# Weight slabs read in rows of two pieces of 4096 bytes

## The diff under test

The transfer of a slab names a largest last dimension of SK * W * 2 = 4096 bytes. A row of 8192 bytes is then described as two pieces of 4096 bytes, and a slab of 128 rows as 256 pieces. Buffers, waits, the order of the slabs, the layout in memory and all other transfers stay.

```diff
@@ def load(s):
                 k = RAW_SLOT[s]
-                sp.dma_start(raw[k][:].rearrange("p k n -> p (k n)"), I["w"][s]).then_inc(raw_ld[k], 16)
+                sp.dma_start(raw[k][:].rearrange("p k n -> p (k n)"), I["w"][s], max_dma_last_dim=SK * W * 2).then_inc(raw_ld[k], 16)
```

## What the kernel has to compute

```python
def mixer(h, ...):                        # h: (B, S, 2048)
    q_f, k_f, v_f, log_f, q_d, k_d, v_d = project_in(h, w_in, b_forget)   # w_in (2048, 7688)
    o_fox = fox attention over 8 heads (samples: 2048 cached tokens, paged)
    o_dil = dilated window attention, 3 groups of 4 heads
    gates = sigmoid(h @ w_gate + b_gate)                                  # w_gate (2048, 4096)
    g_fox, g_dil = split(gates, 2)
    return (g_fox * (o_fox @ w_o_fox) + g_dil * (o_dil @ w_o_dil)) @ w_out

x = x + rmsnorm(mixer(rmsnorm(x, g_pre_mix)), g_post_mix)
x = x + rmsnorm(swiglu(rmsnorm(x, g_pre_ffn), w_gate_up, w_down), g_post_ffn)
# w_gate_up (2048, 11264), w_down (5632, 2048)
```

## Baseline

| | us |
|---|---|
| median of 3 runs | 974.76 |
| lowest and highest | 974.03, 978.19 |
| span of the profiled execution (core 0, the slowest of 8) | 998.9 |
| spans of the cores in it | 972.9 to 998.9 |
| TensorE matmul busy | 740.6 (74%) |
| VectorE, ScalarE, GpSimd busy | 206.0, 167.7, 110.4 |
| DMA data in all | 307.66 MB, mean 308 GB/s |
| chain that ended last | DMA 63%, TensorE 29% |

### Profiler output for the unedited kernel

How to read it: one execution, slowest core, us unless ns; L and a number is a source line. 1 busy time by engine, 2 the same in 40 slices (tenths; PEclk the granted TensorE clock), 3 DMA queues, 4 the chain that set the end, 5 groups by cost and what they waited for, 6 DMA issues and landing times.

```text
span 998.9 us, 10521 instructions; the slowest of 8 cores (972.9 to 998.9 us)
## 1 busy us (share of the span) xinstructions
PE 740.6 (74%) x4484; PEld 339.2 (34%) x4484; DVE 206.0 (21%) x292; ACT 167.7 (17%) x268; POOL 110.4 (11%) x128
## 2 busy tenths in 40 slices
PE   2699799999989897895766566666666666666664
PEld 0124676776676565563211121111111111111110
DVE  2732333224243222220111021111111111000001
ACT  0512222123232221220211121000000000000010
POOL 2731031003401022000040100000000000000000
PEclk9779788888999898999899689999999999999999
DMA  9999587986999999999899999999999999999994
GB/s 280 335 265 332 155 280 234 302 264 232 267 332 301 324 303 312 318 324 323 296 336 336 284 339 333 343 333 342 336 339 336 335 344 331 345 336 339 337 338 177
DMA packets 49416, 307.66 MB, mean 308 GB/s; under 512 B 7269, under 2 KB 7509, under 8 KB 16533
## 3 DMA queue, kind: packets, MB, share of 16 engines
q1 hardware_dynamic: 38650, 271.23, 81.6%
q0 software_dynamic: 8160, 24.84, 8.5%
q10 hardware_dynamic: 2560, 10.91, 3.4%
HBM read 298.52 MB, written 12.63 MB: 311 GB/s over the span
## 4 chain that ended last, share of the span: by engine, by line
DMA 63%; PE 29%; DVE 2%; ACT 2%; POOL 2%; issue 1%; SPq 1%; DVEq 0%; ACTq 0%
DMA raw<-in_w 53%; PE ps L890 10%; PE ps L875 4%; DMA kv<-in_cache_fox_v,idx 3%; PE ps L877 3%; PE ps L876 3%; DMA x_ctx<-in_x_ctx 2%; DMA gates<-in_b_gate 2%; DMA kv<-in_win_k 2%; PE ps L899 1%; PE ps L993 1%; PE ps L997 1%; PE ps L1013 1%; DMA out_kv_own<-v_own 1%; DVE sums_ctx L1546 1%
## 5 line engine op out<-in xcount | busy, mean ns | idle before, releaser
L890 PE MATMUL ps<-raw,m_st 128*40 128x512 f32 x832 | 207.1, 623 | 114.4 <-DMA raw<-in_w 111.6
L890 PE MATMUL ps<-raw,h_own 128*40 128x512 f32 x544 | 153.9, 693 | 32.6 <-DMA raw<-in_w 14.7
L890 PEld LDWEIGHTS ps<-raw,m_st 128*40 128x40 f32 x832 | 46.8, 120 | 264.6 <-DMA raw<-in_w 135.9
L890 PE MATMUL ps<-raw,hid_st 128*40 128x512 f32 x352 | 85.9, 610 | 48.1 <-DMA raw<-in_w 46.7
L875 PE MATMUL ps<-h_ctx_hi,hi 128*128 128x264 f32 x384 | 117.5, 306 | 0.0
L877 PE MATMUL ps<-h_ctx_hi,lo 128*128 128x264 f32 x384 | 114.8, 299 | 0.0
L876 PE MATMUL ps<-h_ctx_lo,hi 128*128 128x264 f32 x384 | 114.7, 299 | 0.0
L875 PEld LDWEIGHTS ps<-h_ctx_hi,hi 128*128 128x128 f32 x384 | 79.4, 207 | 4.1 <-issue 4.1
L876 PEld LDWEIGHTS ps<-h_ctx_lo,hi 128*128 128x128 f32 x384 | 79.6, 207 | 0.0
L877 PEld LDWEIGHTS ps<-h_ctx_hi,lo 128*128 128x128 f32 x384 | 79.3, 206 | 0.0
L1520 DVE TENSOR_TENSOR lo<-raw,hi 128x1024 fp32r<-128x1024 f32 x48 | 56.6, 1220 | 83.3 <-ACT hi L1220 83.3
(11 more groups left out here) (284 smaller groups left out, 552.7 us busy)
## 6 DMA issues: line engine op xcount, KB each, us to landing
raw<-in_w SPq DMA_DIRECT2D x252, 1024.0 KB, 32.5
kv<-in_win_k POOLq DMA_DIRECT2D x6, 512.0 KB, 18.8
kv<-in_win_v POOLq DMA_DIRECT2D x6, 512.0 KB, 13.2
out_win_k<-kv ACTq DMA_DIRECT2D x6, 448.0 KB, 9.7
out_win_v<-kv ACTq DMA_DIRECT2D x6, 448.0 KB, 10.8
x_ctx<-in_x_ctx SPq DMA_DIRECT2D x1, 2112.0 KB, 21.5
out_win_k<-in_win_k ACTq DMA_DIRECT2D x4, 512.0 KB, 10.0
out_win_v<-in_win_v ACTq DMA_DIRECT2D x4, 512.0 KB, 8.3
```

What stands on the lines that cost most here:

```text
L890: ins = mm(ps[LO * i:LO * i + N, b_, :], st[:, k, :], w[:, 2 * u + i, :], start=k < k0 + 2, stop=k >= k1 - 2)
```

## Measured

The edit cost 1.1% of the run time.

| | before | after |
|---|---|---|
| median of 5 runs, us | 978.19 | 987.78 |
| lowest, us | 974.03 | 986.71 |
| ratio, 95% interval | | 1.0113 (1.008 to 1.0146) |

The change made the kernel 1.1% slower, 11 us by the ratio.

The account below looks back on a forecast made before the run. The prediction took the weight stream, with DMA engines busy 99% of the time from 600 to 800 us, to bound the kernel. It summed 975 + 2 us for the further pieces = 977 us, 8 times in 10 between 966 and 993.

Parts of the forecast that it names:

- What bounds the kernel: Weight stream from 600 to 800 us: DMA engines busy 99% at 336 to 338 GB/s, TensorE's matmuls 63 to 64%.
- The step that failed: Weight stream: held by the memory's rate, so a further piece costs 1 ns, some 2 us over 2,016 pieces per engine.
- The term: Weight stream: 2,016 more pieces on each engine at an estimated 1 ns, some 2 us added.
- The likeliest case of 977 us, no change: Whole kernel: time within 0.5% of before, chance 0.48; the point forecast was 977 us.
- The rival way: Weight stream: engines pay for each piece, 333 to 321 GB/s, about 1004 us; slower by over 0.5% had chance 0.30.
- Issue and the depth of the queue: SyncE's weight queue: issue even doubled to 0.82 us stays under 3.1 us a slab; half the slabs don't run dry.
- The first half: Cached keys in the first half: may come through sooner at the weights' cost; total bytes the same, counted zero.

## Looking back

### Why the prediction was wrong in its step and held in its range

**The main cause, as measured.** Each contiguous piece of a DMA costs its engine time of its own, here 7 to 9 ns of the stream's time when the data comes from memory. The records of single packets show it: the median one took 309 ns with 8192 bytes, 159 with 4096 and 84 with 2048, so that each further piece adds 9 ns. The weight stream was the bound, so the price was paid in full there: with two pieces of 4096 bytes a row in place of one of 8192 the stream went from 339 to 332 GB/s between 600 and 850 us, a slab from 3.10 to 3.16 us, and the time rose by 1.1% (interval 0.8% to 1.5%). With four pieces of 2048 bytes it went to 322 GB/s, where the kernel with whole rows measured beside it had 341, and the cores of a die whose granted clocks were all at 0.94 or above (an undisturbed die) took 1001.7 us in place of 966.3. Transfers of 1 MB from SBUF to SBUF, with no device memory in them and no compute beside them, fell from 420 to 405 and 380 GB/s as rows were cut into two and four.

**What bounds the kernel: right.** The forecast said that the weight stream sets the end and that DMA engines busy 99% of the time at 338 GB/s leave nothing to hide in. With the pieces cut in two only for the 154 slabs of the second half, where the weights have the DMA engines nearly alone, the cores of an undisturbed die took 976.9 us in place of 966.3: nearly the whole loss.

**The step that failed.** The forecast took the stream "as held by the memory's rate, not by the count of pieces", and so put a further piece at 1 ns, 2 us in all. The first half of that sentence is true in part: reads from memory do wait, and the neighbour has a part in it, as one core read 419 GB/s when its neighbour stopped and about 330 before. The second half doesn't follow. Engines with 4096-byte pieces can deliver 405 GB/s from SBUF, and 407 to 420 from memory while the neighbour stands still, more than the 342 of two cores that read at once, and yet the 342 fell to 334. The price of a piece and the wait for memory add up in an engine that is always busy; neither hides the other. In the kernels from 600 to 850 us the wait, mean less median packet, is 76 ns for 8192 bytes in one piece, 74 in two and 72 in four. The term was 2,016 pieces at 1 ns; with the measured 7.5 ns it is 15 us if every slab is bound by its transfer. The kernel lost 11. That the rest is hidden where TensorE sets the pace in the first half is argued and not tested; there the matmuls fill over 90 us of each 100 and the DMA engines aren't full, as on core 3 of the kernel before:

```profile
100.00:200.00 100.00, 93.57 (x765) 68.57 (x766) 34.83 (x66) 26.69 (x38) 15.32 (x22) 0.97 0.90 280
200.00:300.00 100.00, 92.03 (x759) 66.61 (x759) 39.82 (x56) 31.06 (x48) 24.28 (x38) 0.97 0.95 293
```

The likeliest case of 977 us, no change, is therefore a miss. 987.78 lies in the range of 966 to 993 because the range was wide, not because the term was right.

The Trainium skill, HBM Reference, Specifications (TRN2), gives a pair of cores about 716 GB/s, 358 for each, and about 425 for one alone; the trace agrees in kind, with 342 and 419 measured here. The Trainium skill, DMA: Bandwidth & Descriptors, section Why small descriptors are slow (HBM only), gives a packet a fixed overhead of about 3 cycles inside the DMA engine and says that transfers from SBUF to SBUF don't suffer from small descriptors. The first part is in line with the price measured for each piece, 9 ns; for the second the measurement decides, and it shows the price from SBUF too, 11 to 12 ns.

**The rival way: right in kind, too large.** The forecast named as the strongest way to a slower end that the engines pay for each piece, at the 4% by which a queue with pieces of 4.3 KB was slower, and gave 1004 us. The mechanism is the one that ruled. The size was taken from stores and copies and put on all 264 MB of weights, 30 us; the weight stream lost 2% and the kernel 11 us.

**Issue and the depth of the queue: right.** The forecast said that SyncE has time to issue and that a queue with fewer slabs doesn't run dry. By the time to landing the changed kernel had about 7 slabs under way in place of 11 (22.9 us and not 33.7). Whole rows with at most 7 slabs under way landed after 21.5 us and kept 341 GB/s, with a ratio of 1.004 (0.9986 to 1.0094) and 965.2 us in place of 966.3 on an undisturbed die. An issue into an empty queue took no longer: two slabs took 0.94 us, before 0.91.

**The first half: right.** The forecast said that smaller pieces may let the cached keys through sooner, and counted zero for it. On core 3 the cached keys landed after 10.0 us in place of 12.2 and the cached values after 10.6 in place of 15.8. The output projection began 1.8 us later than before on core 3 and 2.3 us sooner on core 5, so no gain or loss stands out there.

**What stays open.** That the two costs add is measured; why the wait for memory stays the same for each byte when the engines ask for it more slowly is not, nor is what sets the rate of two cores that read at once. The rates lose 8 to 9 ns a piece from memory and 11 to 12 from SBUF, while the median packets from memory show 9; these differences of a few ns weren't taken apart.

### What to carry to other kernels

Where a stream of transfers keeps the DMA engines full, count the pieces on each engine and give each about 8 ns: rows of 8192 bytes cut in two cost 2% of the stream here, cut in four 6%. Reads that wait for memory beside a busy neighbour did not hide this price, with the engines 99% busy. How many transfers were under way didn't matter at this size: 7 MB gave the rate of 11.

### What the runs showed of the hardware that was not expected

From SBUF to SBUF the price of a piece is as large as from memory or larger (11 to 12 ns against 8 to 9). A core read 419 GB/s from memory while its neighbour stood still and 342 with it, and the change between the two came within a few microseconds. The wait for memory falls on a few packets: in the kernel before seven in ten of the 8192-byte packets from 600 to 850 us took within a tenth of the shortest, 307 ns, and one in twenty over 700 ns. SyncE's issue of a slab takes as long as the queue makes it: the median over the kernel was 2.1 us on core 3 of the kernel before and 0.33 us when at most 7 slabs were under way, which the next line shows (its issues on core 5 of that run; shortest, median and longest ns), with no gain or loss of time.

```profile
L645 SPq DMA_DIRECT2D raw<-in_w x252: 327/328/1672, 2.1 to 936.9; - x126
```
